# Three seven-product weight chunks instead of two in ten of eleven up-projection blocks, with fewer and earlier hand-overs of the partial sums

### What does this kernel compute?

```python
def conv_ffn(h, w_up, conv_w, conv_b, w_down):       # w_up 2048 x 11264, w_down 5632 x 2048
    u = h @ w_up
    u = lax.conv_general_dilated(u, conv_w[:, None, :], window_strides=(1,),
                                 padding=[(CONV_WIDTH - 1, 0)], ...) + conv_b
    gate, val = jnp.split(u, 2, axis=-1)
    return (jax.nn.silu(gate) * val) @ w_down

for i in range(DEPTH):                               # DEPTH = 2
    y = rmsnorm(h, ln_mix[i])
    h = h + (diff_attention(y, ...) if i % 2 == 0 else dilated_attention(y, ...))
    h = h + conv_ffn(rmsnorm(h, ln_ffn[i]), ...)
```

### What does the change do?

From the second block on every block has the form `THREE`. `sum_u` makes two additions over two banks each in place of four over one. TensorE starts a block once the first two extra banks have been read (`p6_out`) and waits for the other two (`combined`) only ahead of its upper half. VectorE's splits of gated values in the last block move, and in the dilated attention the copies `b_take` stand ahead of the splits of their step.

```diff
-UP_ENTRIES = [THREE if t % 2 else TWO for t in range(FB // 4)]
+UP_ENTRIES = [THREE if t > 0 else TWO for t in range(FB // 4)]
@@ combine (VectorE)
-                chain.step(nc.vector.tensor_tensor(u[:, 1, :], p6, u[:, 0, :], ALU.add))
-                chain.settle()
+                nc.vector.tensor_tensor(u[:, 1, :], p6, u[:, 0, :], ALU.add).then_inc(p6_out, 1)
+                dve.wait_ge(p6_out, tg + 1)
@@ sum_u (VectorE)
-                for i in range(2 * M):
-                    nc.vector.tensor_tensor(u[:, i, :], psum[:, up_bank(layer, odd) + i, :], u[:, i, :],
-                                            ALU.add).then_inc(u_summed, 1)
+                for i in range(M):
+                    rows = slice(2 * i, 2 * i + 2)
+                    own = psum[:, up_bank(layer, odd) + 2 * i:up_bank(layer, odd) + 2 * i + 2, :]
+                    nc.vector.tensor_tensor(u[:, rows, :], own, u[:, rows, :], ALU.add).then_inc(u_summed, 1)
@@ scale_u (ScalarE)
-                    act.wait_ge(u_summed, 4 * tg + i + 1)
+                    act.wait_ge(u_summed, M * tg + i // M + 1)
@@ up_block (VectorE)
                 if UP_ENTRIES[t] is TWO:
                     split_up(c + 5)
                     add_weights(*pairs[1])
+                    split_up(c + 6)
+                else:
                     if last:
                         split_h(layer, 0)
                     split_up(c + 6)
-                    if last:
-                        split_h(layer, 1)
-                else:
-                    split_up(c + 6)
                     add_weights(*pairs[2])
-                for at in range(c + 7, end + 1):
+                split_up(c + 7)
+                if last:
+                    split_h(layer, 1)
+                for at in range(c + 8, end + 1):
                     split_up(at)
@@ b_head (VectorE)
+                    if e == 3:
+                        b_take(c + e, h, odd)
                     if e + LEAD + 1 == B_ONES[0]:
                         b_add_weights(c + B_ONES[0], c + B_SUMS[0])
                     split_ahead(c, e)
...
-                    if e == 3:
-                        b_take(c + e, h, odd)
@@ plain_square (TensorE)
                 for half, i, tile in SQUARE:
+                    if half == 1 and i == 0 and upper_free is not None:
+                        upper_free()
@@ up_block (TensorE)
-                if t > 0:
-                    pe.wait_ge(combined, tg)
+                at_least(pe, p6_out, tg)
@@ down (TensorE)
                     if e == 0:
-                        pe.wait_ge(combined, last)
+                        pe.wait_ge(p6_out, last)
```

More of the change, by code:

```diff
@@ L357, in trunk @@
         mix_ready, mix_hi, mix_lo = sem("mix_ready"), sem("mix_hi"), sem("mix_lo")
-        p1_out, combined, u_summed = sem("p1_out"), sem("combined"), sem("u_summed")
+        p1_out, p6_out, combined, u_summed = sem("p1_out"), sem("p6_out"), sem("combined"), sem("u_summed")
         dve_chain = sem("dve_chain")
@@ L878, in up_block @@
                 split_up(c + 6)
+                split_up(c + 7)
                 if last:
-                    chunk_used(act, c + 3)
+                    chunk_used(act, c + 4)
                     split_h(layer, 1)
-                for at in range(c + 7, end + 1):
+                for at in range(c + 8, end + 1):
                     split_up(at)
@@ L889, in up_block @@
                 if last:
-                    chunk_used(act, c + 6)
+                    chunk_used(act, c + 7)
                     split_h(layer, 2)
@@ L1922, in _, with plain_square @@
             SQUARE = ((0, 0, 1), (0, 1, 2), (1, 0, 0), (1, 1, 3))
-            def plain_square(c, x, own, start, stop, high_made, low_made):
+            def plain_square(c, x, own, start, stop, high_made, low_made, upper_free=None):
                 high_made()
                 for half, i, tile in SQUARE:
+                    if half == 1 and i == 0 and upper_free is not None:
+                        upper_free()
                     for m in range(M):
@@ L1978, in fast_sum, with up_entry_of @@
                 low(x[1], 1, c, 3, psum[:, own + 1, :]).then_inc(used, 1)
-            def up_entry_of(c, t, e, own, other):
+            def up_entry_of(c, t, tg, e, own, other):
                 def high_made():
@@ L1988, in up_entry_of, with upper_free @@
                 what, j = UP_ENTRIES[t][e]
+                def upper_free():
+                    at_least(pe, combined, tg)
                 x = [xT[:, 2 * j + i, :, :] for i in range(2)]
                 if what == "std":
-                    plain_square(c, x, own, j == 0, 2 * j + 2 == KB, high_made, low_made)
+                    plain_square(c, x, own, j == 0, 2 * j + 2 == KB, high_made, low_made, upper_free if j == 0 else None)
                 else:
@@ L2023, in up_block @@
                         pe.wait_ge(val_taps, tg)
-                    up_entry_of(c + e, t, e, up_bank(layer, odd), up_bank(layer, 1 - odd))
+                    up_entry_of(c + e, t, tg, e, up_bank(layer, odd), up_bank(layer, 1 - odd))
                     if t == 0:
@@ L2058, in down, with upper_free @@
                     elif what == "std":
-                        plain_square(c + e, x, own, j == 0, False, high_made, low_made)
+                        def upper_free():
+                            pe.wait_ge(combined, last)
+                        plain_square(c + e, x, own, j == 0, False, high_made, low_made, upper_free if e == 0 else None)
                     else:
```

### Where does the old version spend its time?

One profiled execution on the slowest core, in us unless ns is written; L12 is line 12 of the kernel. 1 busy time (PEld: TensorE's weight loads), 2 busy tenths in 40 slices (PEclk: granted clock), 3 DMA queues, 4 the chain that ended last, 5 costly groups with the idle time before them and its releaser, 6 DMA issues.

```text
span 2503.0 us, 30597 instructions
## 1 busy us (share of the span) xinstructions
PE 2495.3 (100%) x11847; PEld 2093.8 (84%) x11847; DVE 2106.8 (84%) x2373; ACT 1422.0 (57%) x1535; POOL 28.9 (1%) x36
## 2 busy tenths in 40 slices
PE   9999999999999999999999999999999999999999
PEld 8988988888888888888888888888888888888887
DVE  6656666999999999998778888776699999999998
ACT  6545555655656566556545545544566665666654
POOL 1000000000000000000000000000000000000000
PEclk9999999999999999999999999999999999999999
DMA  8554554646455557576556666654465655645654
GB/s 282 185 159 159 185 194 137 233 152 235 168 195 193 190 187 245 169 227 192 157 162 188 187 202 182 187 168 152 141 231 172 221 183 170 217 168 202 238 173 161
DMA packets 362227, 472.28 MB, mean 189 GB/s; under 512 B 18997, under 2 KB 215813, under 8 KB 361968
## 3 DMA queue, kind: packets, MB, share of 16 engines
q1 hardware_dynamic: 360448, 465.64, 56.9%
q0 software_dynamic: 1408, 4.76, 0.6%
q10 hardware_dynamic: 240, 0.10, 0.0%
HBM read 468.31 MB, written 3.68 MB: 189 GB/s over the span
## 4 chain that ended last, share of the span: by engine, by line
PE 93%; DVE 3%; ACT 2%; issue 1%; DMA 1%; SPq 0%
PE psum L1907 41%; PE psum L1911 20%; PE psum L1793 8%; PE psum L1794 8%; PE psum L1800 8%; PE psum L2005 1%; DVE w_lo L1078 1%; PE psum L1918 1%; PE psum L1920 1%; PE psum L1919 1%; PE psum L2130 1%; DMA w_raw<-in_f_w_up 1%; PE psum L2094 0%; PE psum L2128 0%; PE psum L1749 0%
## 5 line engine op out<-in xcount | busy, mean ns | idle before, releaser
L1907 PE MATMUL psum<-w_hi,xT 128*128 128x512 f32 x4016 | 1000.4, 390 | 0.3 <-DVE phase L1141 0.3
L1907 PEld LDWEIGHTS psum<-w_hi,xT 128*128 128x128 f32 x4016 | 751.5, 188 | 155.6 <-DVE phase L1141 0.7
L632 ACT ACTIVATE w_hi<-w_raw 128x2048 fp32r<-128x2048 f32 (+1 forms) x342 | 618.7, 1816 | 365.2 <-PE psum L1911 267.6
L1078 DVE TENSOR_TENSOR w_lo<-w_raw,w_hi 128x2048 fp32r<-128x2048 f32 (+1 forms) x342 | 732.1, 2162 | 57.6 <-ACT w_hi L632 57.2
L1911 PE MATMUL psum<-w_lo,xT 128*128 128x512 f32 x2008 | 523.8, 389 | 0.1
L1911 PEld LDWEIGHTS psum<-w_lo,xT 128*128 128x128 f32 x2008 | 376.8, 188 | 79.1 <-DVE w_lo L1078 1.0
L1793 PE MATMUL psum<-w_hi,xT 128*128 128x512 f32 (+1 forms) x1008 | 362.0, 369 | 0.0
L1794 PE MATMUL psum<-w_hi,xT 128*128 128x512 f32 (+1 forms) x1008 | 355.9, 363 | 0.0
L1086 DVE TENSOR_TENSOR w_lo<-w_raw,w_hi 128x2048 fp32r<-128x2048 f32 (+1 forms) x118 | 255.9, 2180 | 54.8 <-ACT w_hi L643 54.5
L643 ACT ACTIVATE w_hi<-w_raw 128x2048 fp32r<-128x2048 f32 (+1 forms) x118 | 215.3, 1830 | 104.1 <-PE psum L1911 58.8
L1070 DVE TENSOR_TENSOR w_lo<-w_raw,w_hi 128x2048 fp32r<-128x2048 f32 (+1 forms) x98 | 188.7, 1941 | 59.5 <-ACT w_hi L621 59.0
(11 more groups left out here) (199 smaller groups left out, 1887.5 us busy)
## 6 DMA issues: line engine op xcount, KB each, us to landing
w_raw<-in_f_w_up SPq DMA_DIRECT2D x352, 512.0 KB, 4.9
w_raw<-in_f_w_down SPq DMA_DIRECT2D x176, 512.0 KB, 5.1
w_raw<-in_b_w_qkv SPq DMA_DIRECT2D x192, 256.0 KB, 4.0
w_raw<-in_a_w_qkv SPq DMA_DIRECT2D x94, 512.0 KB, 4.5
w_raw<-in_b_w_qkv SPq DMA_DIRECT2D x256, 128.0 KB, 2.6
w_raw<-in_a_w_o SPq DMA_DIRECT2D x16, 1024.0 KB, 5.0
w_raw<-in_b_w_qkv SPq DMA_DIRECT2D x32, 512.0 KB, 6.3
w_raw<-in_b_w_o SPq DMA_DIRECT2D x16, 1024.0 KB, 5.0
```

What stands on the lines that cost most here:

```text
L632: nc.scalar.activation(w_hi[:, slot, cols], w_raw[:, slot, cols], ACT.Copy).then_inc(hi_ready, 1)
L1078: nc.vector.tensor_tensor(w_lo[:, slot, cols], w_raw[:, slot, cols], w_hi[:, slot, cols], ALU.subtract).then_inc(lo_ready, 1)
L1907: pe.matmul(o, x[:, h, P * m:P * (m + 1)], hi, start=start and h == 0, stop=False)
```

### What were the times without the change?

| | |
|---|---|
| median of 3 runs | 2505.23 us (2504.09 to 2505.72) |
| the profiled execution | 2504.78 us, span 2503.0 us |
| PE (TensorE) busy | 2495.3 us, 100% |
| DVE (VectorE) busy | 2106.8 us, 84% |
| ACT (ScalarE) busy | 1422.0 us, 57% |
| DMA queue q1, share of 16 engines | 56.9% |

### What did the forecast say?

TensorE was taken to set the pace, VectorE almost as full. Per layer, 5.4 us of new waits and about 1 us in the last block, against 3.4 us of matmuls removed, gave 3 us, 6 in all: 2511 us, range 2498 to 2519.

### Did it help?

The edit cost 0.64% of the run time.

The changed kernel takes 2520.57 us (median; 2519.17 to 2523.76) against 2505.25 us: the ratio is 1.0064 (95% interval 1.0051 to 1.0077), 15.3 us slower. Thirty matmuls are gone and the time has grown.

A forecast was written before the change was run, and what follows sets the result against it.

The forecast's parts named there:

- The side: Whole kernel, direction of the change: slower at a chance of 0.45, faster 0.27, within 0.2% 0.28.
- The main cause: Up projection: VectorE's 1.07 us wait for a slot's load shifts with VectorE and stays; a three-product block costs 44.1 us.
- The gain forecast on TensorE: Ten up-projection blocks change form: 30 matmuls go, 6.8 us in all, 3.4 us per layer, all on the path.
- The new waits in the nine blocks: Nine up-projection blocks per layer: VectorE needs 0.85 us more than TensorE in each; less its lead, 5.4 us of waits.
- a lead of 2.2 us: VectorE's split ended 2.2 us before TensorE used it; this was subtracted once per layer from the new waits.
- the last block of each layer: Last up-projection block, where VectorE also splits the gated values: about 1 us more per layer.
- The hand-overs: Up-projection block sums: adding them in two instructions saves VectorE perhaps 0.2 us per block.
- The copies in the dilated attention: Dilated attention: the copies sit where TensorE hardly waits and bring nothing.
- The strongest other way: Up projection: load wait absorbed, VectorE's 43.1 us fits under TensorE's 43.3, all 6.8 us kept: 2498.5 us; no separate chance.

### Why was the prediction wrong?

The forecast was 2511 us in a range of 2498 to 2519; the median was 2520.57. The side was right and the size was less than half.

**The main cause was forecast and is shown.** The wait was said to be a loop that moves with VectorE: the load of a slot starts when the split four chunks earlier ends, so it can't be caught up. In the changed kernel, where ten of the eleven blocks of a layer have three seven-product chunks, a load (4.77 us) and ScalarE's split (1.93 us) follow one split of VectorE and precede another, VectorE stands still for about 1.06 us in each block, and blocks of the new form take 44.1 us, as forecast, where TensorE needs 43.3. With the combining of the extra banks put into that gap, nothing taken away, the kernel took 2505.02 us in place of 2520.57, and a block 43.28 us. So the cause of the slowdown is that VectorE, 42.7 us busy in a block of 43.3, can't afford a wait of a microsecond; its work alone would have fitted. The Trainium skill, page "DMA: Bandwidth & Descriptors", section "Anatomy of one DMA", splits a transfer into about 2.0 us that don't depend on size and the bytes at 436 GB/s (measured there for loads issued from GpSimd); an estimate from it for the two halves of a chunk together, 1 MB, is 4.4 us, and the trace has 5.2 from the first issue to the start of ScalarE's split, with the next slot's loads issued 1.7 us after the first. By that figure about 2 us of the load would remain however small the chunk; no run here shows it.

**The gain forecast on TensorE was real.** 6.8 us of matmuls were to go. With the wait filled, the nine middle blocks of a layer took 390.1 and 389.8 us against 393.1 and 392.6 before: 3.0 and 2.8 us, 5.8 in all. Eight of the ten blocks whose form changed lie there, 24 matmuls or 5.4 us.

**The new waits in the nine blocks were sized about right.** 5.4 us per layer were forecast, from 0.85 us a block less a lead of 2.2 us. Measured against the kernel with the wait filled, they are 5.5 and 6.9 us (395.6 - 390.1, 396.7 - 389.8). Of the second, 1.1 us come from one load that took 5.84 us, so that VectorE waited 2.18: one late load shifts everything behind it.

**The step that failed is the last block of each layer.** It was put at about 1 us per layer. It cost 3.3 and 3.8 us: 46.59 and 47.11 us where TensorE needs 43.3. VectorE makes three splits of gated values there, of 1.22 us each, all ahead of the block sums. With them it is 46.2 us busy from one block's sums to the next's, where it has 42.7 us of work in the blocks before and TensorE needs 43.3: the block is 2.9 us too long by VectorE's work alone. Before the change the last block had the lighter form (44.4 us of VectorE's work), and VectorE paid for the splits out of its lead: its block sums began 4.6 and 4.4 us ahead of the transposes at the start of that block and 2.4 at its end. Now it arrives 2.6 us ahead, and TensorE already waits for its sums. Even with the combining moved into the gap, the last blocks stayed at 46.22 and 45.97 us, which takes back 4.3 of the 5.8 us gained. And with the lighter form put back in the last blocks alone, they still took 45.91 and 45.70, since the lead didn't come back with it.

Of the 8.4 us by which the difference of the two profiled executions (14.4) exceeds the forecast 6, 5.1 lie in this term, 1.6 in the waits of the nine blocks, and 2.0 ahead of them.

**Two small terms were wrong as well.** The hand-overs (block sums in two additions, TensorE's earlier start) were taken as worth about 0.2 us of VectorE's time a block. The Trainium skill, page "Perfetto Trace Analysis", section "Optimizing Scalar/DVE Operations", says both that grouping operations can raise the throughput of a saturated engine and that, where an engine isn't saturated but holds up others, breaking up its instructions may let work complete sooner. This trace shows both sides: two additions over two banks take VectorE 2.35 us where four took 2.48, and ScalarE can scale the first sum only 0.5 us later (after an addition of 1.22 us, not 0.68). The new forms without the hand-overs took 2517.05 us, 3.5 us less than with them; the intervals of the ratios overlap, the single executions don't, and the last blocks account for 2.3 us of it in the traces. With the old alternating forms the hand-overs changed the time by a ratio of 1.0007 (0.9997 to 1.0016). They were meant to hide a late VectorE, and where it is late they only moved TensorE's wait from the start of the block to the transposes. The copies in the dilated attention, put ahead of the splits, were said to bring nothing. In the kernel before TensorE waited 1.07 us for one of them, and in every kernel that has them earlier this wait is gone, 1.2 us gained in the trace.

**The strongest other way that was named, the wait absorbed and 2498.5 us,** didn't happen by itself. When the wait was filled by hand, the time was 2505.02 and not 2498.5 us, since the last blocks still ran over.

**What stays open.** 1.3 us of the difference between the two profiled executions lies ahead of the changed code and isn't explained by it. Why the load landed sooner in one of the profiled executions, and shortened the loop by 0.2 us a block or more, isn't settled. The copies were never run by themselves: their gain is read from the traces alone.

### What carries over to other kernels?

When an engine feeds a ring of slots, look for the loop that goes through the refill: its end of use, the load, the next engine, and back to the same engine. Such a wait isn't slack that a later engine absorbs; it moves along, and must be added to the engine's busy time before asking whether that fits. If it doesn't, put work that depends on no load into the gap: here one exchange of two steps, with no work removed, was worth 15.5 us. And price a block with extra work at the end of a row of tight ones by the busy time of each engine in it (46.2 us against 43.3 here) and by the lead that arrives there, not by the lead that it had when its neighbours were light.

### What was not expected of the hardware?

A load of the same size from the same code path left VectorE waiting 0.83 us in the median in one profiled execution and 1.06 us in another, and in a loop that TensorE can't hide this shows in full: nine blocks of layer 0 took 393.7 us in one and 395.6 in the other.
